# Expert loop of a two-block transformer kernel: products ordered by weight part, and a slot signal of its own for the high part

## The chip, the cores and the metric

The kernel runs on one core of a Trainium2 chip. The metric is the device time of one execution in microseconds (us), as the median of several executions. In the profile PE is TensorE (matmuls), PEld its weight loads, DVE is VectorE, ACT is ScalarE, POOL is GpSimd and SP is the sync engine, which issues the loads of the weights.

## The reference

The reference is a float32 network on one sequence of 256 rows of width 1024: two blocks with retention, dilated attention and gated feed-forward layers, then a block with a long convolution, neighborhood attention and a gated feed-forward layer, and one with a Fourier mix and a mixture of eight experts. The change touches the mixture of experts alone:

```python
def moe_swiglu(h, w_router, b_router, w1, w3, w2):
    logits = (h @ w_router).astype(jnp.float32) + b_router.astype(jnp.float32)
    top_val, top_idx = lax.top_k(logits, TOP_K)        # TOP_K = 2
    top_w = jax.nn.softmax(top_val, axis=-1)
    gate = jnp.einsum('blk,blke->ble', top_w, jax.nn.one_hot(top_idx, N_EXPERTS, ...))
    out = jnp.zeros_like(h)
    for e in range(N_EXPERTS):                          # 8 experts, width 3584
        out = out + gate[..., e:e + 1] * swiglu(h, w1[e], w3[e], w2[e])
    return out

def swiglu(h, w1, w3, w2):
    return (jax.nn.silu(h @ w1) * (h @ w3)) @ w2
```

## The kernel before

**Precision.** Every float32 operand is cut into a high part and a low part that TensorE takes in its faster format (`w_hi` and `w_lo` for weights, `x_hi` and `x_lo` for the rows, `h_hi` and `h_lo` for the hidden rows). A product is three matmuls into one PSUM bank: high by high (L751), low weight by high rows (L752), high weight by low rows (L753). The rows are the operand that is loaded into the array, the weights stream through it, 512 columns at a time.

**Weights.** They arrive as one stream of 1 MB blocks (128 partitions by 2048 values). SP loads a block into a ring of six raw slots in the expert loop (`raw3` and a part of `big`). Each block is cut in two halves of 1024 columns: ACT copies a half to its high part (L1691, `w_hi<-raw` or `w_hi<-big`), DVE subtracts that from the raw half (L2314, `w_lo`). The parts have four slots (`SPLIT = 4`), so that the half numbered m takes the slot of half m-4. ACT and DVE work two blocks ahead of TensorE (`AHEAD = 2`).

**Signals.** `hi_ready` counts high parts, `split_ready` low parts, and `split_free` the halves whose products are all done. ACT waits for `split_free` of half m-4 before it overwrites the high part (L1690). DVE waits for `hi_ready` alone (L2313). TensorE waits for `split_ready` in `half_block` (L742) ahead of all products of a half. SP waits for `split_ready` before it loads over a raw slot (L500).

**The expert loop.** A loop over items (an expert with up to 128 of its rows; eight items ran in this profile) contains 42 blocks, that is 84 halves of six 512-column matmuls, or 504 matmuls. An item has seven units of 512 hidden columns. In a unit TensorE computes gate columns in bank 4 (`columns`, two blocks) and up columns in bank 6 (two blocks), and then the product with the down weights of the unit before into banks 0 and 1 (`accumulate`, two blocks). Between the two gate blocks stands `turn` (L899): four transposes of the hidden rows of the unit before, into bank 6. ACT copies the turned rows to `h_hi` (L1794, the function `high`), DVE subtracts for `h_lo` (L2646, `low`) and signals `h_cut`. TensorE waits for `h_cut` in `up_free` (L908) before the up columns overwrite bank 6, and in `downs` before the down products.

Order on the engines is that of the program. In a unit DVE runs two subtractions for weights, then `low`, six more for weights, then the product of gate and up (L2653, `hidden`), and four more for weights. ACT's order around the turn is two copies for weights, then `high`, two more copies, then the silu (L1799). At the end of an item TensorE does the last `turn`, then the transposes and products that add the rows of the item before into the result (L1656 to L1596), and then the last down products, which wait for `h_cut`.

Of the kernel before, what the change touches and what calls it, by code (L numbers as in the profile page):

```python
# [44 lines left out]
KD = D // P  # L45
RING = 3
RING_E = 6
SPLIT = 4
# [34 lines left out]
FIRST_BLOCK = {}  # L83
# [41 lines left out]
HERE = At()  # L125
# [40 lines left out]
def build(nc, a, out):  # L166

    ctx = ExitStack()
    with ctx:
        def sb(name, shape, dt=F32):  # L170
            return ctx.enter_context(nc.sbuf_tensor(name, shape, dt))

        def sem(name):
            return ctx.enter_context(nc.semaphore(name))
# [4 lines left out]
        w_hi = sb("w_hi", [P, SPLIT, HALF], FR)  # L179
        w_lo = sb("w_lo", [P, SPLIT, HALF], FR)  # L180
# [39 lines left out]
        ps = ctx.enter_context(nc.psum_tensor("ps", [P, 8, BANK], F32))  # L220
# [139 lines left out]
        def raw(s):  # L360
            return raw3[:, s, :] if s < RING else m_raw[:, s - RING, :]
# [10 lines left out]
        hi_ready = sem("hi_ready")  # L372
        split_ready = sem("split_ready")
        split_free = sem("split_free")
        consts_in = sem("consts_in")
        first_half, x_rows_in, warm_ready = sem("first_half"), sem("x_rows_in"), sem("warm_ready")
        x_in = [sem(f"x_in{t}") for t in range(TT)]
# [358 lines left out]
        def _(pe):  # L736
            mm = nc.tensor.matmul

            def half_block(stage, n, half, at=HERE):

                m = 2 * (FIRST_BLOCK[stage] + n) + half
                pe.wait_ge(split_ready, at.plus(m + 1, 12, 84))  # L742
                return w_hi[:, m % SPLIT, :], w_lo[:, m % SPLIT, :]

            def cut_block(stage, n, at=HERE):

                return [[v.rearrange("p (k w) -> p k w", k=4) for v in half_block(stage, n, h, at)] for h in range(2)]

            def mm3(dst, lhs, rhs, start, stop):

                mm(dst, lhs[0], rhs[0], start=start, stop=False)  # L751
                mm(dst, lhs[0], rhs[1], start=False, stop=False)  # L752
                return mm(dst, lhs[1], rhs[0], start=False, stop=stop)  # L753
# [4 lines left out]
            def x_all(k):  # L758
                return x_hi[:, k, :], x_lo[:, k, :]

            def column_tile(w, k, cols):

                return w[k // 4][0][:, k % 4, cols], w[k // 4][1][:, k % 4, cols]
# [59 lines left out]
            def accumulate(stage, n, lhs, k0, start, stop, at=HERE, tiles=TT):  # L823

                for k in range(2):
                    hi, lo = half_block(stage, n, k, at)
                    for t in range(tiles):
                        for half in range(2):
                            c = slice(half * 512, half * 512 + 512)
                            last = mm3(ps[:, 2 * t + half, :], lhs(k0 + k, t), (hi[:, c], lo[:, c]),  # L830
                                       start and k == 0, stop and k == 1)
                    last.then_inc(split_free, 1)
# [19 lines left out]
            def glu(stage, units, odd, tiles, lhs, at=HERE, per_item=0, after_first=None, in_second=None,  # L852
# [6 lines left out]
                def columns(n, q0, bank, at):  # L859

                    for q in (q0, q0 + 1):
                        hi, lo = (v.rearrange("p (k w) -> p k w", k=2) for v in half_block(stage, n, q % 2, at))
                        for t in range(tiles):
                            for k in range(2):
                                kk = 2 * q + k
                                last = mm3(ps[:, bank + t, :], lhs(kk, t), (hi[:, k, :], lo[:, k, :]),
                                           kk == 0, kk == KD - 1)
                        last.then_inc(split_free, 1)
# [41 lines left out]
                def downs(u, n, start, stop, at, count=2):  # L910
                    pe.wait_ge(h_cut.sem, at.plus(h_cut.after(stage, u), 1, per_item))
                    for b in range(count):
                        accumulate(stage, n + b, h_tile, 2 * b, start and b == 0, stop and b == count - 1, at, tiles)
                        if between:
                            between(n + b)
# [34 lines left out]
                n = 10 + 6 * (units - 2)  # L950
                if odd:
                    gate_free(units, at)
                    w = cut_block(stage, n, at)
                    for t in range(tiles):
                        for k in range(KD):
                            last = mm3(ps[:, 4 + t, 0:T], lhs(k, t), column_tile(w, k, slice(0, T)), k == 0, k == KD - 1)
# [4 lines left out]
                    w = cut_block(stage, n + 1, at)  # L961
                    for t in range(tiles):
                        for k in range(KD):
                            last = mm3(ps[:, 6 + t, 0:T], lhs(k, t), column_tile(w, k, slice(0, T)), k == 0, k == KD - 1)
# [33 lines left out]
            for half in range(2):  # L998
                w = [None, None]
                w[half] = [v.rearrange("p (k w) -> p k w", k=4) for v in half_block("ret_in", 0, half)]  # L1000
                for f in range(2):
                    for k in range(4 * half, 4 * half + 4):
                        if f == 0 and k % 2 == 0:
                            pe.wait_ge(fm_saved.sem, fm_saved.after("x0", k // 2))
                        last = mm3(ps[:, FIRST_BANK[f], 0:T], column_tile(w, k, slice(f, 256, 2)), x_all(k),
                                   k == 0, k == KD - 1)
                last.then_inc(split_free, 1)
            for b in range(1, 8):
                w = cut_block("ret_in", b)
                g = PROJ_BASE["ret_in"] + b  # L1010
                pe.wait_ge(proj_saved.sem, g + 1)
                for f in range(2):
                    for k in range(KD):
                        last = mm3(ps[:, 2 + g % 6, f * T:(f + 1) * T], column_tile(w, k, slice(f, 256, 2)), x_all(k),
                                   k == 0, k == KD - 1)
                last.then_inc(split_free, 2)
# [63 lines left out]
            def first_block_ffn(xa, stage, between=None, gate_bank=None):  # L1080
# [4 lines left out]
               start=True, stop=True).then_inc(rows_ready, 1)  # L1085
# [222 lines left out]
            def in_bank(g):  # L1308

                return 2 + (g0 + g + 2) % 6  # L1310
# [26 lines left out]
            for n in range(2):  # L1337
                w = cut_block("w_in", 2 + n)
                for f in range(2):
# [5 lines left out]
                    for k in range(KD):  # L1345
                        last = mm3(ps[:, in_bank(g), T:2 * T], wf[k], (h_hi[:, k, :], h_lo[:, k, :]),
                                   k == 0, k == KD - 1)
# [157 lines left out]
            for g in range(4):  # L1505
                pe.wait_ge(modulated.sem, modulated.after("m2", g))
                for t in range(TT):
# [3 lines left out]
                    for k in range(2):  # L1511
                        last = mm(ps[:, 4 + i % 4, 0:2 * HALF_WAVES], f_x[:, 2 * g + k, t * P:(t + 1) * P],
                                  f_cs[:, k, 0:2 * HALF_WAVES], start=k == 0, stop=k == 1)
                    last.then_inc(banked.sem, 1)
            for d in range(KD):
                q = d // 2
                if d % 2 == 0:
                    pe.wait_ge(proj_saved.sem, proj_saved.after("four_a", 4 + q))
                for part in range(2):
                    for t in range(TT):  # L1520
                        c = (d % 2) * T + part * P
# [8 lines left out]
                        last = mm(ps[:, 4 + q, o:o + HALF_WAVES - 2 * part], waves, turns, start=t == 0, stop=t == 1)  # L1530
# [16 lines left out]
            for k in range(KD):  # L1547
                if k % 2 == 0:
                    pe.wait_ge(fm_saved.sem, fm_saved.after("m3", k // 2))
                for part in range(2):  # L1550
                    last = mm(ps[0:2 * EXPERTS, 4, 0:T], router_cols[:, k, :], x_all(k)[part],
                              start=part == 0 and k == 0, stop=part == 1 and k == KD - 1)
# [15 lines left out]
            for t in range(TT):  # L1568
                last = mm(ps[:, 5, t * EXPERTS:(t + 1) * EXPERTS], logits_t[:, t * P:(t + 1) * P],
                          both_parts[0:2 * EXPERTS, :], start=True, stop=True)  # L1570
# [60 lines left out]
            with pe.Fori(0, count) as e:  # L1631
                at = At(None, e)
# [40 lines left out]
        def _(act):  # L1673
# [8 lines left out]
            def ahead(stage, n, at=HERE, halves=(0, 1), first=False):  # L1682

                b = FIRST_BLOCK[stage] + n + AHEAD
                if not first:
                    act.wait_ge(landed[SLOT_OF[b]],
                                at.plus(LANDING[b], 32 if b < FIRST_BLOCK["moe"] else 16, 112))
                for h in halves:
                    m = 2 * (b) + h
                    act.wait_ge(split_free, at.plus(m + 1, 12, 84))  # L1690
                    nc.scalar.activation(w_hi[:, m % SPLIT, :], raw(SLOT_OF[b])[:, h * HALF:(h + 1) * HALF], ACT.Copy  # L1691
                                         ).then_inc(hi_ready, 1)

# [90 lines left out]
            def glu(stage, units, odd, tiles, at=HERE, per_item=0, after_turn=None, in_second=None,  # L1784
                    before_last=None, beside=None, early=None):
                def block(n, at):
                    ahead(stage, n, at)
                    if beside:
                        beside(n)
# [25 lines left out]
                if early:  # L1815
                    ahead(stage, -1, at, (1,))
# [437 lines left out]
            with act.Fori(0, count) as e:  # L2254
                at = At(None, e)
# [34 lines left out]
        def _(dve):  # L2290
# [17 lines left out]
            def ahead(stage, n, at=HERE, halves=(0, 1)):  # L2308

                b = FIRST_BLOCK[stage] + n + AHEAD  # L2310
                for h in halves:
                    m = 2 * (b) + h
                    dve.wait_ge(hi_ready, at.plus(m + 1, 12, 84))  # L2313
                    V.tensor_tensor(w_lo[:, m % SPLIT, :], raw(SLOT_OF[b])[:, h * HALF:(h + 1) * HALF],  # L2314
                                    w_hi[:, m % SPLIT, :].bitcast(F32), ALU.subtract).then_inc(split_ready, 1)
# [178 lines left out]
            def mixer_residual():  # L2494
# [34 lines left out]
                tile_low("m1", 0, 1)  # L2529
                tile_low("m1", 1, 0)  # L2530
                ahead("mix_out", 3)
                tile_low("m1", 1, 1)
                dve.wait_ge(fm_saved.sem, fm_saved.after("m1", 3))
# [182 lines left out]
            for half in range(2):  # L2716
                for q in (2 * half, 2 * half + 1):
                    dve.wait_ge(fm_hi.sem, fm_hi.after("x0", q))
                    c = slice(2 * q, 2 * q + 2)
# [233 lines left out]
            for n in range(2):  # L2953
                ahead("w_in", n)
                dve.wait_ge(in_hi, n + 1)
                c = slice(2 * n, 2 * n + 2)
# [327 lines left out]
            with dve.Fori(0, count) as e:  # L3284
                at = At(None, e)
# [224 lines left out]
```

## Time and profile before

| what | value |
|---|---|
| median of 3 runs | 2433.66 us (2433.19 to 2435.12) |
| the profiled execution | 2430.91 us, of which 2428.6 us from first to last instruction |
| expert loop in it | 1421.0 to 2415.4 us |
| TensorE busy over the span | 2390.4 us, 98% |
| VectorE busy | 1905.2 us, 78% |
| ScalarE busy | 1484.2 us, 61% |
| queue of the weight loads | 62.3% of the sixteen DMA engines' time |

A busy TensorE is not TensorE at its peak, since matmuls overlap and their ends are modelled: a matmul of 512 columns is shown as 0.39 us long although the next one starts earlier. For this kernel the distance between the starts of two matmuls is therefore the measure, and it is read from the timeline of the engine.

### The profile page before, as it was taken

Reading aid. Unit: us, or ns where it says so; the run is one execution under the profiler, and the core shown is the slowest. Engines: PE = TensorE matmul, PEld = TensorE weight load, DVE = VectorE, ACT = ScalarE, POOL = GpSimd, SP = SyncE. Lnnn points to the kernel's source line nnn. Section 1 sums busy time; section 2 is a strip of 40 time slices with the busy share of each in tenths; the row PEclk is TensorE's granted clock in tenths of the full one; section 3 lists DMA queues with packets and bytes.
Section 4 is the critical chain, followed back from the end, with each engine's and each line's share of the span. In section 5 each row is a group of like instructions: output and inputs, shape, how many; then the busy total and the mean of one; then the engine's idle time right before and its main releaser. Section 6 shows DMA issues by size and latency. Waiting matters only on the chain.

```text
span 2428.6 us, 35301 instructions
## 1 busy us (share of the span) xinstructions
PE 2390.4 (98%) x12640; PEld 2017.2 (83%) x12640; DVE 1905.2 (78%) x2281; ACT 1484.2 (61%) x1818; POOL 136.7 (6%) x169
## 2 busy tenths in 40 slices
PE   9999999999989999998999999999999999999998
PEld 8787888999977788996888878888888888888886
DVE  7667876555578677467996589999999999999998
ACT  4455443455554444465544478787878787878786
POOL 0000000000010001162110000000000000000000
PEclk9999999999999999999999899999999999999999
DMA  7455765666567653476896369898989999999995
GB/s 286 156 192 220 266 240 177 192 166 160 165 154 276 260 208 96 115 139 214 312 377 224 138 231 370 337 372 337 374 333 373 339 368 342 367 348 359 352 357 228
DMA packets 102241, 638.67 MB, mean 263 GB/s; under 512 B 12330, under 2 KB 13797, under 8 KB 34240
## 3 DMA queue, kind: packets, MB, share of 16 engines
q1 hardware_dynamic: 81648, 562.31, 62.3%
q0 software_dynamic: 20496, 75.01, 12.1%
q8 instruction: 69, 1.13, 0.2%
q14 instruction: 28, 0.23, 0.0%
HBM read 631.70 MB, written 1.14 MB: 261 GB/s over the span
## 4 chain that ended last, share of the span: by engine, by line
PE 91%; DVE 5%; ACT 2%; issue 1%; DMA 0%; DVEq 0%; SPq 0%; ACTq 0%
PE ps L751 27%; PE ps L753 27%; PE ps L752 27%; PE ps L899 1%; PE ps L986 1%; PE ps L1139 1%; ACT w_hi L1691 1%; PE ps L1281 1%; DVE w_lo L2314 1%; PE ps L1166 1%; PE ps L773 1%; PE ps L1150 1%; DMA raw<-in_stream 0%; DVE h_lo L2646 0%; ACT hid L2104 0%
## 5 line engine op out<-in xcount | busy, mean ns | idle before, releaser
L2314 DVE TENSOR_TENSOR w_lo<-raw,w_hi 128x1024 fp32r<-128x1024 f32 x709 | 858.9, 1225 | 386.7 <-ACT w_hi L1691 364.3
L1691 ACT ACTIVATE w_hi<-raw 128x1024 fp32r<-128x1024 f32 x721 | 755.7, 1059 | 619.5 <-PE ps L753 608.9
L751 PE MATMUL ps<-w_hi,x_hi 128*128 128x512 f32 (+1 forms) x1936 | 740.7, 383 | 8.5 <-DVE x_lo L2331 4.0
L753 PE MATMUL ps<-w_hi,x_lo 128*128 128x512 f32 (+1 forms) x1936 | 724.6, 374 | 0.0
L752 PE MATMUL ps<-w_lo,x_hi 128*128 128x512 f32 (+1 forms) x1936 | 723.5, 374 | 0.0
L751 PEld LDWEIGHTS ps<-w_hi,x_hi 128*128 128x128 f32 x1936 | 364.6, 188 | 91.4 <-issue 17.8
L753 PEld LDWEIGHTS ps<-w_hi,x_lo 128*128 128x128 f32 x1936 | 364.5, 188 | 66.6
L2314 DVE TENSOR_TENSOR w_lo<-big,w_hi 128x1024 fp32r<-128x1024 f32 x336 | 404.0, 1222 | 19.9
L1691 ACT ACTIVATE w_hi<-big 128x1024 fp32r<-128x1024 f32 x336 | 357.8, 1065 | 96.2 <-PE ps L753 96.2
L752 PEld LDWEIGHTS ps<-w_lo,x_hi 128*128 128x128 f32 x1936 | 365.0, 189 | 61.5 <-issue 1.2
L751 PE MATMUL ps<-w_hi,h_hi 128*128 128x512 f32 x760 | 297.2, 391 | 1.1
L752 PE MATMUL ps<-w_lo,h_hi 128*128 128x512 f32 x760 | 295.8, 389 | 0.0
L753 PE MATMUL ps<-w_hi,h_lo 128*128 128x512 f32 x760 | 295.8, 389 | 0.0
L751 PE MATMUL ps<-x_hi,w_hi 128*128 128x256 f32 x672 | 193.1, 287 | 1.9 <-issue 1.5
L752 PE MATMUL ps<-x_lo,w_hi 128*128 128x256 f32 x672 | 190.9, 284 | 0.0
L753 PE MATMUL ps<-x_hi,w_lo 128*128 128x256 f32 x672 | 190.8, 284 | 0.0
L751 PEld LDWEIGHTS ps<-w_hi,h_hi 128*128 128x128 f32 x760 | 142.7, 188 | 35.0 <-issue 6.0
L753 PEld LDWEIGHTS ps<-w_hi,h_lo 128*128 128x128 f32 x760 | 142.7, 188 | 29.8
L752 PEld LDWEIGHTS ps<-w_lo,h_hi 128*128 128x128 f32 x760 | 142.7, 188 | 29.1
L751 PEld LDWEIGHTS ps<-x_hi,w_hi 128*128 128x128 f32 x672 | 130.1, 194 | 5.3 <-issue 3.2
L752 PEld LDWEIGHTS ps<-x_lo,w_hi 128*128 128x128 f32 x672 | 130.2, 194 | 0.5 <-issue 0.2
L753 PEld LDWEIGHTS ps<-x_hi,w_lo 128*128 128x128 f32 x672 | 130.1, 194 | 0.0
(430 smaller groups left out, 2150.7 us busy)
## 6 DMA issues: line engine op xcount, KB each, us to landing
raw<-in_stream SPq DMA_DIRECT2D x360, 1024.0 KB, 4.8
big<-in_stream SPq DMA_DIRECT2D x168, 1024.0 KB, 4.8
big<-in_w_ada POOLq DMA_DIRECT2D x48, 1024.0 KB, 7.4
big<-bias_rows POOLq DMA_DIRECT2D x16, 384.0 KB, 6.6
n_rows<-in_na_rpb POOLq DMA_DIRECT2D x32, 96.0 KB, 6.1
ln_gb<-in_ln_gain POOLq DMA_DIRECT2D x4, 512.0 KB, 5.5
ln_gb<-in_ln_bias POOLq DMA_DIRECT2D x4, 512.0 KB, 6.4
ln_gb<-gate_rows POOLq DMA_DIRECT2D x4, 512.0 KB, 5.1
```

The source lines that it names most:

```text
L751: mm(dst, lhs[0], rhs[0], start=start, stop=False)
L752: mm(dst, lhs[0], rhs[1], start=False, stop=False)
L753: return mm(dst, lhs[1], rhs[0], start=False, stop=stop)
L773: last = nc.tensor.transpose(ps[:, first_bank + q, o:o + P], src[:, t, c * P:(c + 1) * P], ident)
L899: last = nc.tensor.transpose(psf[:, o:o + P], h_tok[:, t, f * P:(f + 1) * P], ident)
L986: last = mm(ps[:, bank, 2 * f:2 * f + 1], ada_acc(hl, f // 8)[:, c], ones[:, 0:1], start=True, stop=True)
L1139: last = mm(dst, q, k, start=start, stop=stop)
L1150: last = nc.tensor.transpose(psf[:, o:o + P], a_p[:, 384 * it + q * P:384 * it + (q + 1) * P], ident)
L1166: mm(both, values[:, 0, :, :], rows, start=part == 0 and g == 0, stop=False)
L1281: last = mm(ps[:, SPECTRUM_BANK[i], :], y_dft[:, part, t, f * P:(f + 1) * P], src, start=t == 0, stop=t == TT - 1)
L1691: nc.scalar.activation(w_hi[:, m % SPLIT, :], raw(SLOT_OF[b])[:, h * HALF:(h + 1) * HALF], ACT.Copy).then_inc(hi_ready, 1)
L2314: V.tensor_tensor(w_lo[:, m % SPLIT, :], raw(SLOT_OF[b])[:, h * HALF:(h + 1) * HALF], w_hi[:, m % SPLIT, :].bitcast(F32), ALU.subtract).th ...
```

## The change

In the expert loop alone, the six products of a half are put in another order: the four that need the high weight part come first (with the high rows and the low rows), then the two that need the low part. TensorE waits for `hi_ready` ahead of the first four, and for `split_ready` only ahead of the last two. The fourth product signals a new semaphore, `high_free`; the sixth signals `split_free` as before. ACT, before it overwrites a high part, waits for `high_free` of the half that had the slot and for the `split_ready` of that half (DVE reads the high part too), instead of `split_free`. DVE, before it overwrites a low part, waits for `split_free`. Where n is below 0 (in the loop the copy of one half of each item) ACT's old wait stays.

```diff
             def accumulate(stage, n, lhs, k0, start, stop, at=HERE, tiles=TT):
 
                 for k in range(2):
+                    if stage == "moe":
+                        hi = high_part(stage, n, k, at)
+                        rows = lhs(k0 + k, 0)
+                        for half in range(2):
+                            c = slice(half * 512, half * 512 + 512)
+                            mm(ps[:, half, :], rows[0], hi[:, c], start=start and k == 0, stop=False)
+                            last = mm(ps[:, half, :], rows[1], hi[:, c], start=False, stop=False)
+                        last.then_inc(high_free, 1)
+                        lo = low_part(stage, n, k, at)
+                        for half in range(2):
+                            c = slice(half * 512, half * 512 + 512)
+                            last = mm(ps[:, half, :], rows[0], lo[:, c], start=False, stop=stop and k == 1)
+                        last.then_inc(split_free, 1)
+                        continue
                     hi, lo = half_block(stage, n, k, at)
...
                     for q in (q0, q0 + 1):
+                        if stage == "moe":
+                            hi = high_part(stage, n, q % 2, at).rearrange("p (k w) -> p k w", k=2)
+                            for k in range(2):
+                                kk = 2 * q + k
+                                rows = lhs(kk, 0)
+                                mm(ps[:, bank, :], rows[0], hi[:, k, :], start=kk == 0, stop=False)
+                                last = mm(ps[:, bank, :], rows[1], hi[:, k, :], start=False, stop=False)
+                            last.then_inc(high_free, 1)
+                            lo = low_part(stage, n, q % 2, at).rearrange("p (k w) -> p k w", k=2)
+                            for k in range(2):
+                                kk = 2 * q + k
+                                last = mm(ps[:, bank, :], lhs(kk, 0)[0], lo[:, k, :], start=False, stop=kk == KD - 1)
+                            last.then_inc(split_free, 1)
+                            continue
...
                     m = 2 * (b) + h
-                    act.wait_ge(split_free, at.plus(m + 1, 12, 84))
+                    if stage == "moe" and n >= 0:
+
+                        act.wait_ge(split_ready, at.plus(m - SPLIT + 1, 12, 84))
+                        act.wait_ge(high_free, at.plus(2 * n + h + 1, 12, 84))
+                    else:
+                        act.wait_ge(split_free, at.plus(m + 1, 12, 84))
                     nc.scalar.activation(w_hi[:, m % SPLIT, :], raw(SLOT_OF[b])[:, h * HALF:(h + 1) * HALF], ACT.Copy
                                          ).then_inc(hi_ready, 1)
...
                     m = 2 * (b) + h
+                    if stage == "moe" and n >= 0:
+                        dve.wait_ge(split_free, at.plus(m + 1, 12, 84))
                     dve.wait_ge(hi_ready, at.plus(m + 1, 12, 84))
```

The new functions `high_part` and `low_part` are `half_block` cut in two: the first waits for `hi_ready` and returns the high slot, the second waits for `split_ready` and returns the low slot.

## Rows read from the trace of the kernel before

**Rows 1.** The page: span, then busy us (share) and instructions of the engines.

```profile
span 2428.6 us, 35301 instructions
PE 2390.4 (98%) x12640; PEld 2017.2 (83%) x12640; DVE 1905.2 (78%) x2281; ACT 1484.2 (61%) x1818; POOL 136.7 (6%) x169
```

**Rows 2.** Windows (header names columns): a unit, an item, the expert loop.

```profile
core 0: us, PE busy (x) PEld busy (x) DVE busy (x) ACT busy (x) POOL busy (x), PEclk, DMA share, GB/s
1702.99:1720.00 17.01, 17.01 (x78) 13.83 (x77) 15.71 (x15) 13.74 (x14) 0.00 (x0) 1.00 0.97 371
1436.80:1561.05 124.25, 124.11 (x563) 101.38 (x562) 114.09 (x110) 99.52 (x104) 0.00 (x0) 1.00 0.93 354
1421.00:2415.40 994.40, 993.25 (x4498) 810.97 (x4496) 912.34 (x873) 796.13 (x832) 0.00 (x0) 1.00 0.92 349
```

**Rows 3.** Waits of the expert loop: us in total, times, longest us.

```profile
ACT w_hi L1691 <- PE ps L753: 198.0, 599, 2.2
DVE w_lo L2314 <- ACT w_hi L1691: 39.4, 98, 1.4
PEld ps L751 <- issue: 17.0, 49, 0.6
```

**Rows 4.** Timeline of PE from one turn to the next: start us, us, what.

```profile
1702.31 0.39 PE L751 MATMUL ps<-w_hi,x_hi 128*128 128x512 f32 x1
...
1702.76 0.39 PE L753 MATMUL ps<-w_hi,x_lo 128*128 128x512 f32 x1
1702.99 0.60 PE L899 MATMUL ps<-sq,hid 128*128 128x128 f32 x4
...
1705.96 0.39 PE L753 MATMUL ps<-w_hi,x_lo 128*128 128x512 f32 x1
1706.25 0.49 PE L751 MATMUL ps<-w_hi,x_hi 128*128 128x512 f32 x1
1706.58 0.40 PE L752 MATMUL ps<-w_lo,x_hi 128*128 128x512 f32 x1
...
1708.66 0.39 PE L752 MATMUL ps<-w_lo,x_hi 128*128 128x512 f32 x1
1708.88 0.39 PE L753 MATMUL ps<-w_hi,x_lo 128*128 128x512 f32 x1
1709.11 0.39 PE L751 MATMUL ps<-w_hi,x_hi 128*128 128x512 f32 x1
...
1717.95 0.39 PE L751 MATMUL ps<-w_hi,x_hi 128*128 128x512 f32 x1
```

**Rows 5.** Timeline of PE at the same place one unit later.

```profile
1722.98 0.39 PE L753 MATMUL ps<-w_hi,x_lo 128*128 128x512 f32 x1
1723.24 0.49 PE L751 MATMUL ps<-w_hi,x_hi 128*128 128x512 f32 x1
1723.57 0.39 PE L752 MATMUL ps<-w_lo,x_hi 128*128 128x512 f32 x1
```

**Rows 6.** Timeline of PEld (weight loads) at the first place.

```profile
1705.73 0.19 PEld L753 LDWEIGHTS ps<-w_hi,x_lo 128*128 128x128 f32 x1
1706.24 0.19 PEld L751 LDWEIGHTS ps<-w_hi,x_hi 128*128 128x128 f32 x1 [0.32 <-issue]
```

**Rows 7.** Timeline of ACT around that turn (in brackets: idle before, releaser).

```profile
1701.83 1.06 ACT L1691 ACTIVATE w_hi<-raw 128x1024 fp32r<-128x1024 f32 x1 [0.29 <-PE ps L753]
1703.19 1.06 ACT L1691 ACTIVATE w_hi<-raw 128x1024 fp32r<-128x1024 f32 x1 [0.30 <-PE ps L753]
1704.16 0.58 ACT L1794 ACTIVATE h_hi<-ps 128x512 fp32r<-128x512 f32 x1
```

**Rows 8.** Timeline of DVE around that turn.

```profile
1702.93 2.59 DVE L2314 TENSOR_TENSOR w_lo<-raw,w_hi 128x1024 fp32r<-128x1024 f32 x2
1705.43 0.69 DVE L2646 TENSOR_TENSOR h_lo<-ps,h_hi 128x512 fp32r<-128x512 f32 x1
1706.12 2.58 DVE L2314 TENSOR_TENSOR w_lo<-raw,w_hi 128x1024 fp32r<-128x1024 f32 x2
```

**Rows 9.** Timeline of PE at the end of an item.

```profile
1663.69 0.39 PE L1596 MATMUL ps<-m_yc_lo,m_selt 128*128 128x512 f32 x1
1664.22 0.49 PE L751 MATMUL ps<-w_hi,h_hi 128*128 128x512 f32 x1
1664.55 0.40 PE L752 MATMUL ps<-w_lo,h_hi 128*128 128x512 f32 x1
```

**Rows 10.** Timeline of DVE at the end of that item.

```profile
1663.41 0.68 DVE L2646 TENSOR_TENSOR h_lo<-ps,h_hi 128x512 fp32r<-128x512 f32 x1
```

**Rows 11.** DMA issues of 1500 to 2400 us: KB each, median us to landing.

```profile
big<-in_stream SPq DMA_DIRECT2D x153, 1024.0 KB, 4.8
```

More of the change, by code:

```diff
@@ L374, in build @@
         split_free = sem("split_free")
+        high_free = sem("high_free")
         consts_in = sem("consts_in")
@@ L743, in half_block, with high_part, low_part @@
                 return w_hi[:, m % SPLIT, :], w_lo[:, m % SPLIT, :]
+            def high_part(stage, n, half, at=HERE):
+                m = 2 * (FIRST_BLOCK[stage] + n) + half
+                pe.wait_ge(hi_ready, at.plus(m + 1, 12, 84))
+                return w_hi[:, m % SPLIT, :]
+            def low_part(stage, n, half, at=HERE):
+                m = 2 * (FIRST_BLOCK[stage] + n) + half
+                pe.wait_ge(split_ready, at.plus(m + 1, 12, 84))
+                return w_lo[:, m % SPLIT, :]
             def cut_block(stage, n, at=HERE):
```

## The prediction

> **What bounds the kernel now.** I read the page first, then the windows of the expert loop, its waits, and the timelines of the engines around one place. TensorE is busy for 98% of the span [rows 1], and in the loop for 993.25 of 994.40 us at full clock [rows 2]. So nothing is gained there unless the distance between matmul starts shrinks. That distance is the second thing to read: from 1709.11 to 1717.95 us lie 39 products, 8.84 us or 0.2267 us each, with six changes of half in between [rows 4]. A change of half carries today's wait for the low part and today's increment of `split_free`, and it costs nothing that can be seen: 1708.66, 1708.88, 1709.11. At this distance the 504 products of an item take 114.3 us of its 124.25 us; most of the rest is transposes and the gather and scatter products, which the change doesn't touch.
>
> The waits come third. ACT's copies wait for TensorE 599 times, 198.0 us in all, and DVE for ACT 39.4 us, but TensorE's weight loads stand in this list only with 49 waits that end in "issue" [rows 3]. So the long wait that the change shortens, ACT's for a slot, isn't TensorE's: weights are ready in time. What the 49 are is seen in the timelines. After a turn, TensorE does two halves of gate columns, and then the first up product starts at 1706.25 instead of 1705.96 + 0.2267 = 1706.19, and the next one at 1706.58 [rows 4]. The weight load ahead of it started only at 1706.24, when it was due at 1705.96 [rows 6]. By the code this is `up_free`, which waits for `h_cut`, and DVE's `h_lo` ended at 1705.43 + 0.69 = 1706.12 [rows 8], 0.12 us before the load. The path is thus: slot freed, ACT's second copy for weights, ACT's `h_hi`, behind DVE's second subtraction for weights DVE's `h_lo`, TensorE. The tasks for weights are on it because they stand ahead of the hidden rows on both engines.
>
> **The price of the stalls.** Rows 4: 1706.58 - 1705.96 = 0.62 us where two steps of 0.2267 are due, 0.167 lost. One unit later 1723.57 - 1722.98 = 0.59, 0.137 lost [rows 5]. I take 0.155. It happens after the second to the sixth turn of an item; after the first, a further set of transposes (`next_low`) gives DVE the time. Five by eight items is 40 stalls, 6.2 us. Behind the seventh turn, at the end of the item, the stall is longer: 1664.55 - 1663.69 = 0.86 where 0.453 is due, 0.41 lost [rows 9], with `h_lo` ending at 1664.09 [rows 10]; eight of these are 3.3 us. 48 stalls and the loop's first load make the 49 [rows 3]. After a stall the distance stays longer for a while: 1706.58 to 1708.66 is nine steps in 2.08 us, 0.04 above nine times 0.2267 [rows 4]; 40 times that is 1.6 us, of which part belongs to the turn itself. The most that the change can win here is 6.2 + 3.3 + 1.6 = 11.1 us.
>
> **The change, part by part.** *Earlier high slots.* `high_free` comes two products before `split_free`, 0.45 us. The copy that started at 1703.19 followed the product of 1702.76 [rows 4, 7]; it will follow that of 1702.31 and start at 1702.74. ACT is free then, since the copy before, 1701.83 to 1702.89, moves by the same 0.45 to an end at 1702.44. The copy ends at 1703.80 instead of 1704.25. `h_hi` needs the transposes, which end at 1702.99 + 0.60 = 1703.59 [rows 4], so it starts at about 1703.71 and ends at 1704.29 instead of 1704.74 [rows 7]. DVE's second subtraction, which ended at 1702.93 + 2.59 = 1705.52, ends at about 1705.07, and `h_lo` at about 1705.66 instead of 1706.12. With the same 0.12 us to the load, it can start at 1705.78; it is due at 1705.96. The stall goes with 0.18 us to spare.
>
> This needs DVE to be able to run 0.45 us earlier round the whole unit. It is busy for 15.71 of 17.01 us [rows 2], so it has 1.3 us of spare time in a unit in which to catch up, and today it spends spare time waiting for ACT [rows 3]. ACT has 3.3 us.
>
> At the end of an item `h_lo` moves from 1664.09 to 1663.63, the load can start at 1663.75 and is due at 1663.69; some 0.08 of the 0.41 us stays, and 0.33 by eight is 2.6 us.
>
> *The low part waited for later.* Worth nothing: TensorE doesn't wait for weights at a change of half [rows 3, 4].
>
> *New waits.* TensorE gets one more wait and one more increment in each of 84 by 8 = 672 halves. No row shows such a pair in mid-half. The nearest is that at the change of half, which costs 0 [rows 4]; the far end is a wait that truly stops the engine, 0.155 each or 104 us, which is excluded as long as the low part is there, and it was there ahead of all six products before. A gain of its own I exclude: nothing leaves the stream. I take 0. Behind the new wait on TensorE the low products queue, and the next half's; DVE's subtraction for a half isn't started later than before, so they don't wait longer. DVE's new wait for `split_free` is met before its `hi_ready`: the copy between them takes 1.06 us [rows 7] and starts only 0.45 before `split_free`. Behind it would queue `h_lo` and the hidden product. ACT's wait for `split_ready` of half m-4 was met before TensorE's low products of that half, and `high_free` comes just ahead of these; DVE's lead makes it early. Behind it queue `h_hi` and the silu, which are needed as above.
>
> *Order of the products.* The same six weight loads and matmuls, with other neighbours. Today's stream holds steps with the same rows loaded again (L751 to L752), with other rows (L752 to L753) and with another bank (halves of the down products, within the 39); all have 0.2267 on average [rows 4]. Cost 0.
>
> *Loads.* SP issues on `split_ready`, up to 0.45 us earlier. The queue is at 0.93 in an item and 0.97 in a unit [rows 2], with 4.8 us to landing [rows 11] against a ring of six blocks, each worth 17.01/6 = 2.8 us. An item faster by 1% asks for 1% more; cover stays.
>
> **Sum.** 6.2 + 2.6 + about 1.0 of the 1.6 = 9.8 us. The profiled execution took 2430.91 us around a span of 2428.6, so 2421.1 on its terms; it was 2.75 us under the median of the runs. From the median: 2433.66 - 9.8 = 2423.9, said as 2424.0. A measurement tells about 0.2%, 4.9 us, from no change.
>
> **Rivals.** *No effect* (2430 to 2434). DVE's `h_lo` doesn't move, because DVE's own queue, not ACT, decides its start. For it speaks that DVE is busy for 92% of a unit, and that no wait for ACT is listed right ahead of the pair at 1702.93 [rows 8]; against it that this pair takes 2.59 us where `h_lo` follows it at once, with small gaps in it that only a late copy explains. With half the shift, 0.22 us, the load would start at 1706.02, 0.06 late, and up to half of the gain is lost, 2429.
>
> *Slower* (2442). TensorE pays for its extra event in mid-half. The mechanism is the longer step behind a break: if every product ran at 2.08/9 = 0.231 instead of 0.2267 us, 4032 of them cost 18 us, and with the gain the kernel is 8 us slower. It decides from 9.8/672 = 0.015 us per half. Against it: the changes of half in rows 4. The Trainium skill, TensorE: Matmul & The Clock Gate, The cost: per-tile semaphore tail, says that increments of matmuls serialize, with 26.3 ns for each; by that, as an estimate, 672 increments would cost 17.7 us and the time would be 2441.6. The trace speaks against it: with an increment at each change of half, these steps are no longer than others [rows 4].
>
> *The loads become the bound* (2433 and above): the queue would have to be full; it is at 0.93 over an item.
>
> **Chances.** The forecast, all or nearly all stalls gone (2422 to 2427): 0.68. Part of them: 0.10, half of it over 4.9 us. No effect: 0.12. Slower, by events or order in TensorE's stream: 0.09. Loads: 0.01, without a change that can be told. Faster 0.73, same 0.18, slower 0.09. The range runs from 2421.5, all of 11.1 us and a little for the runs' spread, to 2434.5, no effect with that spread; it leaves out the slower cases. The likeliest case's own range is 2422 to 2427.
>
> **What would show it.** Right: the 49 waits on issue become few; the first up product follows at 0.23 us; an item takes about 123.0 us instead of 124.25; ACT's `h_hi` starts about 0.7 us after the turn instead of 1.17; DVE's `h_lo` ends about 2.7 us after it instead of 3.12. Wrong: steps between the fourth and fifth product longer than 0.2267, waits of TensorE for `w_lo`, or `h_lo` still ending 3.1 us after the turn because DVE runs without gaps.

## The result, and the profile after

The changed kernel takes 2417.99 us (median of 5, 2416.39 to 2418.7) against 2433.19 for the kernel before (median of 5 there, 2427.58 to 2435.12): ratio 0.994, 95% interval 0.9929 to 0.9951. It is faster, as forecast, but by 15.2 us between these medians where 9.8 were forecast, and below the range of 2421.5 to 2434.5.

The two profiled executions are 2418.70 and 2430.91 us, 12.2 apart. The windows of the changed kernel answer to [rows 2], with the same columns: an item, a unit, the loop from its third to its last product for an expert (the first two still lie 0.63 to 0.64 us apart, here and in the kernel before), and the stretch behind it.

```profile
1436.15:1559.08 122.93, 122.93 (x563) 101.79 (x562) 114.12 (x110) 99.00 (x105) 0.00 (x0) 1.00 0.94 359
1576.82:1593.62 16.80, 16.80 (x78) 13.91 (x77) 15.71 (x15) 13.64 (x15) 0.00 (x0) 1.00 0.98 374
1421.12:2403.91 982.79, 982.79 (x4494) 813.67 (x4493) 911.75 (x871) 791.10 (x831) 0.00 (x0) 1.00 0.92 353
2403.91:2416.70 12.79, 3.20 (x10) 1.71 (x8) 7.04 (x13) 5.28 (x10) 0.00 (x0) 0.67 0.21 82
```

An item takes 122.93 us instead of 124.25 (forecast about 123.0), a unit 16.80 instead of 17.01. The waits of the loop, in answer to [rows 3]:

```profile
ACT w_hi L1737 <- PE ps L895: 110.6, 368, 1.1
ACT w_hi L1737 <- PE ps L845: 76.0, 216, 1.9
DVE w_lo L2362 <- ACT w_hi L1737: 28.6, 89, 1.0
PEld ps L844 <- issue: 1.4, 8, 0.2
```

ACT still waits for TensorE for about as long (now for the products with the low rows, L895 and L845, which give the slot free). That long wait was never the matter. The 49 waits of the weight loads have become eight, of 1.4 us in all, and these are the ends of the items.

The timeline of PE behind a turn, in answer to [rows 4] (L894 and L895 are the products with the high weight part, L900 those with the low part, L940 the turn):

```profile
1576.14 0.39 PE L895 MATMUL ps<-w_hi,x_lo 128*128 128x512 f32 x1
1576.36 0.62 PE L900 MATMUL ps<-w_lo,x_hi 128*128 128x512 f32 x2
1576.82 0.60 PE L940 MATMUL ps<-sq,hid 128*128 128x128 f32 x4
...
1579.33 0.39 PE L895 MATMUL ps<-w_hi,x_lo 128*128 128x512 f32 x1
1579.56 0.61 PE L900 MATMUL ps<-w_lo,x_hi 128*128 128x512 f32 x2
1580.01 0.39 PE L894 MATMUL ps<-w_hi,x_hi 128*128 128x512 f32 x1
1580.24 0.39 PE L895 MATMUL ps<-w_hi,x_lo 128*128 128x512 f32 x1
```

The first up product at 1580.01 and the one behind it follow at 0.227 us each, 0.45 us for the two steps from the second L900 product (1579.79) on; in [rows 4] the same two steps took 0.62 us. ACT and DVE around that turn, in answer to [rows 7] and [rows 8]:

```profile
1576.56 1.06 ACT L1737 ACTIVATE w_hi<-raw 128x1024 fp32r<-128x1024 f32 x1 [0.30 <-PE ps L895]
1577.53 0.58 ACT L1840 ACTIVATE h_hi<-ps 128x512 fp32r<-128x512 f32 x1
```

```profile
1576.37 2.59 DVE L2362 TENSOR_TENSOR w_lo<-raw,w_hi 128x1024 fp32r<-128x1024 f32 x2
1578.87 0.69 DVE L2694 TENSOR_TENSOR h_lo<-ps,h_hi 128x512 fp32r<-128x512 f32 x1
```

The copy starts 0.42 us after the fourth product of the half (1576.14), as it started 0.43 after the sixth before. `h_hi` starts 0.71 us behind the turn (1.17 before, forecast 0.7), and `h_lo` ends at 1579.56, 2.74 us behind it (3.13 before, forecast about 2.7).

### The profile page after: what moved, and what is told of

Read it like the earlier page. It is cut to its first block, busy times and chain, and to the rows that moved or that the text cites. A ratio compares the mean times of both kernels' runs of the same rounds, so it can differ in the third digit from the quotient of the medians.

```text
span 2416.7 us, 36621 instructions
## 1 busy us (share of the span) xinstructions
PE 2381.0 (99%) x12640; PEld 2020.1 (84%) x12640; DVE 1905.8 (79%) x2281; ACT 1480.9 (61%) x1818; POOL 137.0 (6%) x169
## 4 chain that ended last, share of the span: by engine, by line
PE 92%; DVE 4%; ACT 1%; issue 1%; DMA 1%; POOL 0%; SPq 0%; DVEq 0%; ACTq 0%; POOLq 0%
PE ps L764 15%; PE ps L766 14%; PE ps L765 14%; PE ps L894 8%; PE ps L895 8%; PE ps L900 8%; PE ps L844 4%; PE ps L845 4%; PE ps L850 4%; PE ps L940 2%; PE ps L1027 1%; PE ps L1180 1%; PE ps L1322 1%; DVE w_lo L2362 1%; PE ps L1207 1%
## 5 line engine op out<-in xcount | busy, mean ns | idle before, releaser
L764 PE MATMUL ps<-w_hi,x_hi 128*128 128x512 f32 (+1 forms) x1040 | 382.9, 368 | 8.5 <-DVE x_lo L2379 4.0
L766 PE MATMUL ps<-w_hi,x_lo 128*128 128x512 f32 (+1 forms) x1040 | 375.9, 361 | 0.0
L765 PE MATMUL ps<-w_lo,x_hi 128*128 128x512 f32 (+1 forms) x1040 | 375.5, 361 | 0.0
L894 PE MATMUL ps<-w_hi,x_hi 128*128 128x512 f32 x896 | 355.0, 396 | 0.0
L895 PE MATMUL ps<-w_hi,x_lo 128*128 128x512 f32 x896 | 349.3, 390 | 0.0
L900 PE MATMUL ps<-w_lo,x_hi 128*128 128x512 f32 x896 | 276.3, 390 | 0.0
L900 PEld LDWEIGHTS ps<-w_lo,x_hi 128*128 128x128 f32 x896 | 168.2, 188 | 36.2
L895 PEld LDWEIGHTS ps<-w_hi,x_lo 128*128 128x128 f32 x896 | 168.4, 188 | 33.5 <-issue 0.2
L894 PEld LDWEIGHTS ps<-w_hi,x_hi 128*128 128x128 f32 x896 | 168.3, 188 | 33.6 <-issue 0.2
L844 PE MATMUL ps<-w_hi,h_hi 128*128 128x512 f32 x448 | 174.5, 390 | 0.0
L845 PE MATMUL ps<-w_hi,h_lo 128*128 128x512 f32 x448 | 174.4, 389 | 0.0
L850 PE MATMUL ps<-w_lo,h_hi 128*128 128x512 f32 x448 | 138.0, 389 | 0.0
```

The costliest lines, as they stand in the source:

```text
L844: mm(ps[:, half, :], rows[0], hi[:, c], start=start and k == 0, stop=False)
L845: last = mm(ps[:, half, :], rows[1], hi[:, c], start=False, stop=False)
L850: last = mm(ps[:, half, :], rows[0], lo[:, c], start=False, stop=stop and k == 1)
L894: mm(ps[:, bank, :], rows[0], hi[:, k, :], start=kk == 0, stop=False)
L895: last = mm(ps[:, bank, :], rows[1], hi[:, k, :], start=False, stop=False)
L900: last = mm(ps[:, bank, :], lhs(kk, 0)[0], lo[:, k, :], start=False, stop=kk == KD - 1)
```

## The experiments

All are compared with the kernel before on the same chip. The edits shown are against the changed kernel, that of low_first against the kernel before. In the loop itself the profiled executions of a kernel differ by 0.1 us, so the window of the loop tells more than the whole time; both are given.

**The kernel before, once more (again_before).**

> The kernel before once more, unchanged. Theory A (the change gains what its loop shows, 10.5 us between the two profiles, and the rest of the 15.2 us between the medians is scatter of the stages ahead of the loop): ratio 1.000, an item of the loop again 124.2 us, and the start of the loop moves by 1 to 3 us from one profile to the next. Theory B (in most executions the loop before is slower than in the one that was profiled): an item of about 124.8 us here.

Ratio 0.9996 (0.9987 to 1.0004), 2431.39 us. Its windows: a stretch ahead of the loop, and the loop; and then the loop of the first profile of the kernel before, with the same ends.

```profile
670.00:720.00 50.00, 44.61 (x301) 38.29 (x301) 37.21 (x64) 26.58 (x45) 3.55 (x6) 1.00 0.56 102
1420.82:2414.11 993.29, 992.13 (x4494) 810.43 (x4493) 911.76 (x870) 795.33 (x831) 0.00 (x0) 1.00 0.91 350
```

```profile
1421.76:2415.02 993.26, 992.11 (x4494) 810.53 (x4493) 911.34 (x870) 795.24 (x831) 0.00 (x0) 1.00 0.92 350
```

**The changed kernel, twice more (again_after, after_third).**

> The changed kernel once more, unchanged. Theory A: 10 to 12 us faster than before (ratio 0.9952 to 0.9958), an item of 122.9 us. Theory B: 14 to 16 us faster (0.9935 to 0.9942), with the whole of it to be found in the loop of the two profiles of this chip.

> The changed kernel a third time. The loop gains 10.5 us in each pair of profiles so far, the stretch behind it 0.9. Theory A: the rest of the difference between the medians is scatter of the stages ahead of the loop, so the mean over all executions closes on a gain of 11.4 to 12 us (ratio 0.995), the loop (first to last product of an expert) again takes 982.8 us. Theory B: 14 us or more again, ratio 0.9935 to 0.9945, so that the change also moves the stages ahead of the loop.

Ratios 0.9937 (0.9926 to 0.9949) and 0.9956 (0.9939 to 0.9972). The same windows, of the second execution and then the loop of the third:

```profile
670.00:720.00 50.00, 44.60 (x299) 38.26 (x297) 34.98 (x62) 25.02 (x44) 2.39 (x3) 0.97 0.54 106
1426.46:2409.28 982.82, 982.82 (x4494) 813.65 (x4493) 911.90 (x871) 790.30 (x831) 0.00 (x0) 1.00 0.92 353
```

```profile
1422.13:2404.86 982.73, 982.73 (x4495) 814.24 (x4493) 911.56 (x871) 790.15 (x831) 0.00 (x0) 1.00 0.92 353
```

The loop is 993.3 us twice before and 982.8, 982.8, 982.7 after: 10.5 us, in every pair. What varies is its start: 1421.12, 1426.46 and 1422.13 with the change, 1421.76 and 1420.82 in the two profiles of the kernel before. In the stretch ahead of it, whose code is the same in both kernels, the granted clock also differs between executions (0.97 here and 1.00 above from 670 to 720 us); that this is what moves the start is not shown. So theory B, a slower loop in other executions, falls: the loop of again_before is not longer. The ratio of again_after alone would have spoken for theory B (0.9935 to 0.9942 expected, 0.9937 measured), that of after_third for theory A.

All executions together, 17 of the changed kernel have a mean of 2418.6 us and 48 of the kernel before, from the runs at its side, one of 2431.5, each with a standard deviation of 2.8. The difference is 12.9 us, with an error of 2.8 times the root of 1/17 + 1/48, which is 0.79, so 12.9 with an interval of about 1.6. That is more than the 11.4 to 12 that theory A expected of the mean, but the gain that the profiles show (below, 11.6) lies in the interval; of the 15.2 of the first medians some 2 us are chance. Whether the change also does something ahead of the loop, worth the 1.3 us between 12.9 and 11.6, can't be told from scatter; the starts of the loop listed above are no earlier with the change.

**The later wait and the new order alone (low_late).** TensorE waits as in the change, but nothing signals the high slot.

```diff
-                        last.then_inc(high_free, 1)
...
-                    if stage == "moe" and n >= 0:
-
-                        act.wait_ge(split_ready, at.plus(m - SPLIT + 1, 12, 84))
-                        act.wait_ge(high_free, at.plus(2 * n + h + 1, 12, 84))
-                    else:
-                        act.wait_ge(split_free, at.plus(m + 1, 12, 84))
+                    act.wait_ge(split_free, at.plus(m + 1, 12, 84))
...
-                    if stage == "moe" and n >= 0:
-                        dve.wait_ge(split_free, at.plus(m + 1, 12, 84))
```

> One part alone: the new order of products and the separate waits of TensorE (high part first, low part only ahead of the fifth product), but no signal for the high slot; ACT waits for split_free as before. Theory A: no gain, within 2 us of before, an item of 124.2 us, because TensorE never waited for the low part; the 48 waits on issue stay. Rival C (order or later wait are worth something in TensorE's stream): 4 us or more faster.

Ratio 1.0005 (0.9996 to 1.0014). The loop, and the waits of its weight loads:

```profile
1424.13:2417.25 993.12, 991.97 (x4494) 811.47 (x4493) 911.69 (x870) 795.19 (x831) 0.00 (x0) 1.00 0.91 350
```

```profile
PEld ps L893 <- ACT w_hi L1730: 12.3, 40, 0.3
PEld ps L844 <- issue: 4.5, 8, 0.6
```

No gain, as theory A had it. The list shows the 40 stalls behind turns and the 8 at the ends of items apart, since they now have different lines. The name ACT in the first row is only the last signal that the load itself waits for; at one such place that copy ended at 1582.37 and the load started at 1584.36, 0.13 us behind the end of `h_lo` at 1584.23, as in [rows 6] and [rows 8].

**The early slot alone (early_slot).** The order and `high_free` of the change, but the wait for the low part ahead of all six products.

```diff
             def high_part(stage, n, half, at=HERE):
-                pe.wait_ge(hi_ready, at.plus(m + 1, 12, 84))
+                pe.wait_ge(split_ready, at.plus(m + 1, 12, 84))
...
             def low_part(stage, n, half, at=HERE):
-                pe.wait_ge(split_ready, at.plus(m + 1, 12, 84))
```

> The other part alone: the new order and the early signal for the high slot, but TensorE waits for split_ready ahead of all six products as before. Theory A: the whole gain, 10 to 12 us faster, an item of 122.9 us. Rival C: half of the gain or less.

Ratio 0.9957 (0.9945 to 0.997), the whole gain in the loop:

```profile
1422.07:2404.88 982.81, 982.81 (x4494) 814.55 (x4493) 911.59 (x871) 790.16 (x831) 0.00 (x0) 1.00 0.92 353
```

**The signal one product later (fifth).**

```diff
-                        last.then_inc(high_free, 1)
...
                             last = mm(ps[:, half, :], rows[0], lo[:, c], start=False, stop=stop and k == 1)
+                            if half == 0:
+                                last.then_inc(high_free, 1)
```

(the same in `columns`, after the first product with the low part)

> The changed kernel with the signal for the high slot one product later: after the fifth, 0.23 us earlier than before the change instead of 0.45. The hidden rows' low part then ends about 2.96 us behind the turn instead of 2.73 (and 3.12 before), so the weight load can start at 3.08 where it is due at 2.97. Theory A (only lateness at the first up product counts): a load late by 0.11 us, most of it hidden since a load takes 0.19 of a step of 0.227; item 122.9 to 123.4 us, 6 to 10.5 us faster in the loop. Rival D (the gain is in proportion to how much earlier the slot is free): half, 5.2 us in the loop, item 123.6.

Ratio 0.9972 (0.9961 to 0.9983). The loop; DVE's `h_lo` behind the turn of 1576.74; the weight load and the product that it would hold up; PE at the end of an item; and the weight load for its down products there:

```profile
1420.60:2406.64 986.04, 986.04 (x4495) 811.55 (x4493) 911.80 (x870) 791.21 (x831) 0.00 (x0) 1.00 0.92 352
```

```profile
1579.02 0.69 DVE L2696 TENSOR_TENSOR h_lo<-ps,h_hi 128x512 fp32r<-128x512 f32 x1
```

```profile
1579.83 0.19 PEld L895 LDWEIGHTS ps<-w_hi,x_hi 128*128 128x128 f32 x1 [0.16 <-ACT w_hi L1739]
```

```profile
1579.93 0.40 PE L895 MATMUL ps<-w_hi,x_hi 128*128 128x512 f32 x1
1580.17 0.39 PE L896 MATMUL ps<-w_hi,x_lo 128*128 128x512 f32 x1
...
1660.92 0.39 PE L1639 MATMUL ps<-m_yc_lo,m_selt 128*128 128x512 f32 x1
1661.30 0.49 PE L844 MATMUL ps<-w_hi,h_hi 128*128 128x512 f32 x1
1661.63 0.40 PE L845 MATMUL ps<-w_hi,h_lo 128*128 128x512 f32 x1
```

```profile
1661.29 0.19 PEld L844 LDWEIGHTS ps<-w_hi,h_hi 128*128 128x128 f32 x1 [0.41 <-issue]
```

The loop gains 7.3 us of the 10.5, inside theory A's range and not the half of rival D. `h_lo` ends at 1579.71, the load starts 0.12 later at 1579.83 where it was due at 1579.71 (the start of the product ahead), and the next two products come 0.01 us late. At the end of the item the load starts at 1661.29, 0.37 us late, and 1661.63 - 1660.92 = 0.71 us for two steps is 0.26 lost. In the changed kernel that place loses 0.03 (below), so eight ends make 1.8 of the missing 3.2 us; the other 1.4 are 0.03 to 0.04 in each of 40 units (from turn to turn a unit takes 16.84 us on average, 16.80 in the changed kernel).

The places shown give one relation: what is lost is the lateness of the load less about 0.11 us. A load 0.12 us late cost 0.01, 0.28 late 0.167 [rows 4, 6], 0.37 late 0.26, and 0.52 late 0.41 at the end of an item in the kernel before, where the load started at 1664.21 and was due at 1663.69 [rows 9]:

```profile
1664.21 0.19 PEld L751 LDWEIGHTS ps<-w_hi,h_hi 128*128 128x128 f32 x1 [0.56 <-issue]
```

**The hidden rows first, with the old signals and the old order (low_first).**

```diff
+                        if u and b == 0 and stage == "moe":
+                            ahead(stage, n, at, (0,))
+                            low(u - 1, at)
+                            ahead(stage, n, at, (1,))
+                            continue
                         block(n + b, at)
                         if u and b == 0:
                             low(u - 1, at)
```

> The kernel before, with its old signals and order of products, and one thing moved: behind a turn, DVE does the low part of the hidden rows ahead of its second subtraction for weights instead of behind it. It then ends about 2.5 us behind the turn instead of 3.12. Theory A (the stall of the first up product is where the gain comes from): the five stalls of a unit go, 0.19 us each with the longer steps behind them, the stall at the end of an item stays; 7 to 8 us faster in the loop, item 123.3 us. Rival C (the gain comes from the order of products or the slot signal itself): no gain.

Ratio 0.9971 (0.9959 to 0.9983). The loop and an item; DVE behind the turn of 1574.17; PE at the first up product:

```profile
1418.08:2403.93 985.85, 984.70 (x4495) 813.67 (x4493) 905.12 (x870) 791.05 (x831) 0.00 (x0) 1.00 0.91 352
1556.43:1679.76 123.33, 123.19 (x564) 101.78 (x562) 113.31 (x110) 99.03 (x104) 0.00 (x0) 1.00 0.94 358
```

```profile
1574.10 1.23 DVE L2314 TENSOR_TENSOR w_lo<-raw,w_hi 128x1024 fp32r<-128x1024 f32 x1
1575.94 0.69 DVE L2646 TENSOR_TENSOR h_lo<-ps,h_hi 128x512 fp32r<-128x512 f32 x1 [0.62 <-ACT h_hi L1794]
1576.55 2.35 DVE L2314 TENSOR_TENSOR w_lo<-raw,w_hi 128x1024 fp32r<-128x1024 f32 x2
```

```profile
1577.13 0.39 PE L753 MATMUL ps<-w_hi,x_lo 128*128 128x512 f32 x1
1577.36 0.39 PE L751 MATMUL ps<-w_hi,x_hi 128*128 128x512 f32 x1
1577.59 0.39 PE L752 MATMUL ps<-w_lo,x_hi 128*128 128x512 f32 x1
```

7.4 us in the loop with no slot freed earlier and no product moved: the five stalls of an item are gone because `h_lo` comes sooner (it ends at 1576.63, 2.46 us behind the turn), and the one at the item's end, where the order wasn't changed, stays (0.86 us for the two steps of [rows 9]). That is the split that was worked out (7 to 8, item 123.3).

**Many more signals (more_incs).** Four more increments in each half of the changed kernel, on a semaphore that nobody waits for.

```diff
-                            mm(ps[:, half, :], rows[0], hi[:, c], start=start and k == 0, stop=False)
+                            mm(ps[:, half, :], rows[0], hi[:, c], start=start and k == 0, stop=False).then_inc(counted, 1)
```

(and likewise on the second, third and fifth product, in `columns` too)

> The changed kernel with a signal that nobody waits for on each of the four products of a half that carry none: 2688 more increments in the loop. By the row of before (a product with an increment is followed at the same distance): 0, the loop again 982.8 us. By the estimate from the Trainium skill (TensorE: Matmul & The Clock Gate, The cost: per-tile semaphore tail), 26.3 ns each: 71 us slower.

Ratio 0.9951 (0.9935 to 0.9968). The loop:

```profile
1419.08:2401.89 982.81, 982.81 (x4494) 814.30 (x4493) 911.59 (x871) 790.18 (x831) 0.00 (x0) 1.00 0.92 353
```

This is the loop of the change: 2688 increments cost less than 0.1 us here. The estimate of 71 us was worked out from a figure that the Trainium skill (TensorE: Matmul & The Clock Gate, The cost: per-tile semaphore tail) gives for the tail of matmuls packed as tiles of one array; it doesn't hold for this stream of full matmuls at 0.2267 us each.

## Why the prediction was right, and where its size was off

*The bound and the path.* Right. The gain is the stall behind `h_cut`: low_late shows that the later wait for the low part and the order are worth nothing, early_slot that the slot signal is worth all, and low_first that 40 of the same stalls can be taken away by another route for the same 7.4 us. The 48 stalls are counted in the waits of low_late, 40 and 8.

*The chain of 0.45 us.* Right at each link but for 0.06 us: the copy 0.42 us after the fourth product, `h_hi` at 0.71, `h_lo` at 2.74, which is 0.39 earlier than before and not 0.45. DVE had the spare time: it is busy for the same 15.71 us of a unit that is now 16.80 long, and does its work sooner. The rival in which DVE's own queue holds `h_lo` fell.

*The new waits and the order.* Right, 0: more_incs for the increments, low_late for the order and the second wait, early_slot (982.81 us without the second wait) once more for the latter.

*The sum in the loop.* The mechanism was right and the terms a little small: 9.8 us forecast, 10.5 measured. From turn to turn a unit takes 16.99 us on average before and 16.80 after (the 17.01 of [rows 2] is the longest of its kind): 0.186 by 40 is 7.4 us, where 6.2 and about 1.0 were forecast. The ends of the items gave 3.0 us, 0.38 each, where 2.6 were forecast. There the prediction charged 0.08 us for a load 0.06 late; the load came 0.15 late and cost 0.03: 1661.05 and 1661.30 follow 1660.82 in 0.48 us where 0.453 is due. By the relation above a load 0.06 late costs nothing, so the rival with half the shift, which was to lose up to half of the gain, was priced wrongly as well.

```profile
1660.82 0.39 PE L1637 MATMUL ps<-m_yc_lo,m_selt 128*128 128x512 f32 x1
1661.05 0.41 PE L844 MATMUL ps<-w_hi,h_hi 128*128 128x512 f32 x1
1661.30 0.39 PE L845 MATMUL ps<-w_hi,h_lo 128*128 128x512 f32 x1
```

```profile
1660.97 0.19 PEld L844 LDWEIGHTS ps<-w_hi,h_hi 128*128 128x128 f32 x1 [0.18 <-issue]
```

*What the sum left out.* The stretch behind the loop, 0.8 us. In the kernel before it is this window, against the 12.79 above:

```profile
2415.02:2428.60 13.58, 3.54 (x10) 1.99 (x8) 7.29 (x14) 5.40 (x11) 0.00 (x0) 0.66 0.20 77
```

DVE's last subtraction for weights stands ahead of the weighting of the last rows there too. It is done sooner, so the weighting starts 0.92 us after the last product instead of 1.31, and the idle time of TensorE ahead of the last scatter is 2.72 us instead of 3.10. These are the first scatter products of the changed kernel and of the kernel before, and DVE's weighting in the former:

```profile
2407.02 0.50 PE L1636 MATMUL ps<-m_yc_hi,m_selt 128*128 128x512 f32 x1 [2.72 <-DVE m_yc_lo L3329]
```

```profile
2418.51 0.50 PE L1595 MATMUL ps<-m_yc_hi,m_selt 128*128 128x512 f32 x1 [3.10 <-DVE m_yc_lo L3281]
```

```profile
2404.83 1.41 DVE L3360 SCALAR_TENSOR_TENSOR work<-ps,stat,ln_gb 128x512 f32<-128x512 f32 x2
```

That is 0.4 of the 0.8 us, and the 2.72 and the 3.10 come back in every profile of the changed kernel and of the kernel before. Most of the other 0.4 lies in the eight scatter products, which start within 2.18 us here (2407.02 to 2409.20) and 2.53 before (2418.51 to 2421.04): among them the granted clock fell from 1.00 to 0.50, the level of 1.2 GHz, and it fell later here. That differs between executions of one kernel too (1.90 us in after_third, 2.84 in again_before), so it can't be put down to the change.

The time around the span also fell, from 2.3 to 2.0 us (2430.91 - 2428.6 and 2418.70 - 2416.7). With 10.5 and 0.8 that is 11.6 us; the other 0.6 of the 12.2 between the two profiles is the start of the loop (1421.76 and 1421.12).

*The range.* This is the step that failed: a low end of 2421.5, worked out as 2433.66 less "all of 11.1 us and a little for the runs' spread". Three parts of it were off. The base of 2433.66 was the median of three executions within 1.9 us of each other; the mean of 48 is 2431.5, 2.1 us lower. (The prediction noted that its profiled execution was 2.75 us under that median, and that on those terms the time would be 2421.1, itself under the low end.) The 11.1 us took the stalls of the loop for the most that could be won, and so put the stretch behind the loop and the time around the span at nothing without a reason; the profiles show 0.8 and 0.3 us there. And the 1.1 us left for spread is less than the 2.8 us of one standard deviation: the executions of the kernel before lie between 2425.08 and 2436.22 us. From 2431.5 the 11.6 us lead to 2419.9, which is already outside the range; the rest, 1.3 us down to the mean of 2418.6 and 0.6 more to the 2417.99 of the first five runs, isn't told from scatter.

## What to carry to other kernels

A long wait in the list (ACT's for a slot, 198 us) may be worth nothing, while a loss of 0.16 to 0.41 us that the busy engine repeats 48 times is nearly the whole gain: look for the steps of the bound engine that are longer than its stream's, and follow these back. A resource freed sooner pays at the task that stands behind it in the same engine's queue, here the hidden rows behind weight copies; then moving that task ahead in the queue is another cure, at no new signal. Take the base and the width of a range from the scatter of many executions and not from three of them and one trace's sum, and follow the change into the stretch behind a loop as well.

## What the runs showed of the hardware that had not been expected

Increments on matmuls are free in this stream, as the prediction had read from its rows against the estimate of 17.7 us: one or five more of them per six products give the same loop within 0.1 us (982.8). A weight load that starts late costs its lateness less about 0.11 us here: 0.01 us when it was 0.12 late, 0.167 when it was 0.28 late, with about nine longer steps behind it. The time around the span is 2.0 us in the kernels that signal `high_free` (the changed kernel, early_slot, fifth, more_incs) and 2.3 to 2.4 in those that don't (the kernel before, low_late, low_first); why was not found.
